# Hybrid mLSTM and Mamba-2 layer: adaLN panels moved between the up layer, the output projection and the two inner norm gaps

## What was changed

The number of panels in each of the two gaps rises from three to four (28 to 31 and 32 to 35). The up layer has 14 panels instead of 15, the output projection none instead of one, and the down layer still six. ScalarE and VectorE no longer make `w_hi` and `w_lo` of the first qk unit inside the down layer; both first qk units are done in the gap. In each gap ScalarE now rounds the next layer's first weights after the third panel's row, ahead of the fourth's.

```diff
-ADA_HEAD, ADA_GAP2, ADA_GAP3 = (4, 0, 5, 1, 6, 2, 7, 3), range(29, 32), range(33, 36)
-ADA_AFTER_UP = dict(zip((3, 7, 11, 13, 15, 17, 21, 23, 27, 29, 31, 35, 37, 39, 41), range(8, 23)))
-ADA_AFTER_DOWN = {2 * a + 1: 23 + a for a in range(6)}
-ADA_AFTER_OUT = {3: 32}
+ADA_HEAD, ADA_GAP2, ADA_GAP3 = (4, 0, 5, 1, 6, 2, 7, 3), range(28, 32), range(32, 36)
+ADA_AFTER_UP = dict(zip((3, 7, 11, 13, 17, 21, 23, 27, 29, 31, 35, 37, 39, 41), range(8, 22)))
+ADA_AFTER_DOWN = {2 * a + 1: 22 + a for a in range(6)}
+ADA_AFTER_OUT = {}
...
             for u in st.range(("down1", 0), ("down1", 2 * KD - 1)):
-                high_ahead(u, st.at["qk", 0])
+                high_ahead(u, st.at["down1", 2 * KD - 1])
...
             ada_row(fill[0])
             root(1)
-            high_ahead(fill[0], st.at["qk", 1])
             ada_row(fill[1])
             ada_row(fill[2])
+            high_ahead(fill[0], st.at["qk", 1])
+            ada_row(fill[3])
             norm_high(1, 3)
...
             root(2)
-            high_ahead(fill[0], st.at["up2", 1])
             ada_row(fill[1])
             ada_row(fill[2])
+            high_ahead(fill[0], st.at["up2", 1])
+            ada_row(fill[3])
             norm_high(2, 6)
...
-                low_ahead(u, st.at["qk", 0])
+                low_ahead(u, st.at["down1", 2 * KD - 1])
```

## What the kernel has to compute

```python
def _layer(x, c, st, p):
    mod = jax.nn.silu(c) @ p['ada_w'] + p['ada_b']            # (9 sequences, 9 * 1024)
    sh1, sc1, g1, sh2, sc2, g2, sh3, sc3, g3 = jnp.split(mod, N_MOD, axis=-1)
    u = _modulate(_rmsnorm(x, p['norm_ff1']), sh1, sc1)
    x = x + 0.5 * g1[:, None, :] * _swiglu(u, p['ff1_w1'], p['ff1_w3'], p['ff1_w2'])
    u = _modulate(_rmsnorm(x, p['norm_mix']), sh2, sc2)
    mq, mk, mv, mo, mi, mf, z, xbc, dtp, ga, gb = _split_cols(u @ p['w_in'])
...
    merged = jax.nn.sigmoid(ga) * ya + jax.nn.sigmoid(gb) * yb
    x = x + g2[:, None, :] * (merged @ p['w_out'])
    u = _modulate(_rmsnorm(x, p['norm_ff2']), sh3, sc3)
    x = x + 0.5 * g3[:, None, :] * _swiglu(u, p['ff2_w1'], p['ff2_w3'], p['ff2_w2'])
```

## Where the time went without the edit

| | before |
|---|---|
| median of 3 runs | 1364.78 us (1361.32 to 1366.56) |
| the profiled execution | 1357.09 us, span 1355.3 us |
| mean granted TensorE clock | 0.979 of full speed |
| TensorE matmul busy | 1278.2 us, 94% |
| TensorE weight load busy | 1161.7 us, 86% |
| VectorE busy | 767.9 us, 57% |
| ScalarE busy | 617.8 us, 46% |
| GpSimd busy | 216.4 us, 16% |
| DMA | 241.56 MB, 178 GB/s |
| matmuls in the chain that ended last | 57% of the span |

### Its profile

The page is one execution under the profiler, slowest core; times in us unless marked ns, Lnnn a source line. Parts: engine busy times, 40 slices in busy tenths (PEclk is TensorE's granted clock), DMA queues, the critical chain, the costliest instruction groups (busy, mean ns, idle before and its releaser), DMA issues.

```text
span 1355.3 us, 22662 instructions
## 1 busy us (share of the span) xinstructions
PE 1278.2 (94%) x9096; PEld 1161.7 (86%) x9096; DVE 767.9 (57%) x1340; ACT 617.8 (46%) x1067; POOL 216.4 (16%) x377
## 2 busy tenths in 40 slices
PE   5899999998999898999999989999999999999997
PEld 2799999997988666778998878788899979999997
DVE  1644445336874455755389676865466565545433
ACT  3433334334667454544355664554563343333342
POOL 4100000002541211111033232321410010000010
PEclk9899999998999999999999999999989999999998
DMA  9957776785332778783673435463335465444551
GB/s 306 257 187 229 234 229 197 226 244 165 124 110 94 250 263 296 253 283 119 173 218 125 139 119 166 138 210 118 116 97 156 155 198 172 141 145 136 150 148 41
DMA packets 258862, 241.56 MB, mean 178 GB/s; under 512 B 8607, under 2 KB 242479, under 8 KB 258710
## 3 DMA queue, kind: packets, MB, share of 16 engines
q1 hardware_dynamic: 249262, 211.03, 50.7%
q0 software_dynamic: 9024, 28.91, 6.1%
q10 hardware_dynamic: 472, 0.17, 0.1%
HBM read 209.88 MB, written 30.21 MB: 177 GB/s over the span
## 4 chain that ended last, share of the span: by engine, by line
PE 57%; DVE 5%; ACT 4%; issue 3%; POOL 1%; DMA 1%; ACTq 0%; DVEq 0%; POOLq 0%
PE bank L820 50%; PE aux L820 6%; ACT w_hi L1522 1%; ACT arena L1508 1%; DVE w_lo L2085 1%; PE aux L817 1%; DVE arena L2255 1%; POOL arena L789 1%; PE bank L817 0%; DMA arena<-in_state_mlstm_C 0%; DMA out_p_C<-arena 0%; ACT L1876 0%; ACT arena L1876 0%; DVE arena L2587 0%; DVE arena L2630 0%
## 5 line engine op out<-in xcount | busy, mean ns | idle before, releaser
L2085 DVE TENSOR_TENSOR w_lo<-ring,w_hi 128x1024 fp32r<-128x1024 f32 (+1 forms) x264 | 336.9, 1277 | 427.9 <-ACT w_hi L1522 427.6
L1522 ACT ACTIVATE w_hi<-ring 128x1024 fp32r<-128x1024 f32 (+1 forms) x264 | 289.4, 1097 | 554.7 <-PE bank L820 548.9
L820 PE MATMUL bank<-u_hi,w_hi 128*128 128x320 f32 x1536 | 277.7, 324 | 6.9 <-ACT u_hi L1547 5.1
L820 PEld LDWEIGHTS bank<-u_hi,w_hi 128*128 128x128 f32 x1536 | 240.5, 195 | 24.5 <-issue 18.8
L820 PE MATMUL bank<-u_lo,w_hi 128*128 128x320 f32 x1536 | 259.1, 312 | 0.0
L820 PE MATMUL bank<-u_hi,w_lo 128*128 128x320 f32 x1536 | 256.6, 309 | 0.0
L820 PEld LDWEIGHTS bank<-u_lo,w_hi 128*128 128x128 f32 x1536 | 236.6, 190 | 0.0
L820 PEld LDWEIGHTS bank<-u_hi,w_lo 128*128 128x128 f32 x1536 | 233.8, 188 | 0.0
L622 POOL TENSOR_TENSOR arena<-arena 128x320 f32<-128x320 f32 x24 | 21.0, 874 | 607.7 <-ACT arena L1534 596.7
L817 PE MATMUL aux<-ident,arena 128*128 128x128 f32 (+6 forms) x404 | 60.3, 274 | 15.9 <-ACT arena L1579 8.8
L820 PE MATMUL bank<-arena 32*128 32x128 f32 (+5 forms) x536 | 55.2, 377 | 16.5 <-issue 6.8
(11 more groups left out here) (362 smaller groups left out, 1515.4 us busy)
## 6 DMA issues: line engine op xcount, KB each, us to landing
ring<-in_w_in SPq DMA_DIRECT2D x52, 1024.0 KB, 5.1
ring<-in_ff_w SPq DMA_DIRECT2D x44, 1024.0 KB, 5.3
ring<-in_ada_w SPq DMA_DIRECT2D x36, 1024.0 KB, 7.8
ring<-in_ff_w SPq DMA_DIRECT2D x32, 704.0 KB, 4.7
arena<-in_state_mlstm_C SPq DMA_DIRECT2D x32, 512.0 KB, 4.3
out_s_C<-arena POOLq DMA_DIRECT2D x32, 512.0 KB, 4.8
ring<-in_w_pa SPq DMA_DIRECT2D x8, 1024.0 KB, 7.6
arena<-in_state_ssm SPq DMA_DIRECT2D x32, 256.0 KB, 3.4
```

The lines of the kernel that those rows point to most:

```text
L820: return nc.tensor.matmul(dst, lhs, rhs, start=first, stop=last)
L1522: nc.scalar.activation(w_hi[v.split_no % 2][:, 0:v.kc, :], panel_part(v), ACT.Copy).then_inc(S["hi_done"], 1)
L2085: V.tensor_tensor(w_lo[r][:, 0:v.kc, :], panel_part(v), w_hi[r][:, 0:v.kc, :].bitcast(FP32), ALU.subtract)\
```

## On the chip

New time over old: 1.0103, so slower.

The changed kernel takes 1376.27 us against 1364.78 us. The ratio is 1.0103, with a 95% interval of 1.0075 to 1.0130; the two medians alone would give 1.0084. One of the five executions of the changed kernel, 1576.57 us at a mean granted clock of 0.747, is no part of the ratio; the other four lie between 1374.04 and 1378.55 us. When both kernels ran once more, the ratio was 1.0081 (1.0052 to 1.0110). So the change makes the kernel 11 to 14 us slower, about 1%, and both intervals lie above 1.

The account below looks back on a forecast made before the run. TensorE was taken to bound the kernel around the change; gap delays of 12.9 to 17.9 us less 2.8 us saved gave 10 to 15 us more, likeliest 14.5 us: 1379.3 us, range 1373.5 to 1384.5 us.

Parts of the forecast that it names:

- The loop of waits: Both gaps: TensorE's third-panel transposition, ahead of the dense pair, waits for VectorE's first mod_add, behind the norm and two w_lo.
- When the pair would end: Dense pair ends at 333.2 to 335.7 us in the first gap, 6.0 to 8.5 us later; second gap 6.9 to 9.4.
- The clock: Dense pair after TensorE's idle time: granted clock 0.50 for about 5 us, which would add 2.5 us to 7.5 us.
- What was saved elsewhere: One panel fewer in the up layer and one fewer in the output projection save TensorE about 2.8 us, overlap taken off.
- ScalarE's late u_hi: In the gaps, u_hi must wait for a weight panel whose slot frees later; claimed to hide behind TensorE's wait.
- strongest way to end not slower: Third transposition not held, fourth panels fill idle time, later u_hi costs about 1 us a gap: 1364 us; same 0.04, faster 0.02.

## Looking back

### Why the prediction was right, and where its sizes were off

**The loop of waits: right, and the main cause.** The prediction said that the third of four gap panels must be transposed before the dense pair (the first two units of the next layer), that this needs the PSUM tile of the first, and that VectorE frees it only behind the norm and two w_lo (the low parts of the weight panels). In the changed kernel TensorE waits 12.1 us and 11.3 us for exactly that `mod_add`, where it waited 2.8 and 2.3 us for u_hi (the rounded input, made by ScalarE) before. The pair starts 9.8 us later in each gap, counted from the gap's first matmul. The wait alone, put into the kernel before with nothing moved, gave a ratio of 1.0133, and the parts of the trace with the gaps grew by 14.6 us; under the whole change they grew by 17.3 us less 2.7 us saved. With the first panel's mod_add done ahead of the norm in the changed kernel, those parts were only 2.7 us longer than before and the ratio 1.0052. The main cause of the slowdown is this wait: taking it away removes about 12 of the 14.6 us.

**When the pair would end: right in place, a little low in the first gap.** The forecast was 333.2 to 335.7 us in the first gap, and the transposition behind the pair came at 335.25 us. Counted from the gap's own first matmul, though, the stretch to that transposition grew from 19.4 us (307.81 to 327.20 us) to 28.1 us (307.12 to 335.25 us), 8.7 us more and just over the 6.0 to 8.5 us given (7.8 us in a second profile of the changed kernel). In the second gap the forecast was 6.9 to 9.4 us; the stretch grew from 17.6 us (1099.37 to 1116.98 us) to 26.4 us (1108.72 to 1135.14 us), 8.8 us more. VectorE was forecast to end its norm at 322.40 us, and then to need two w_lo, one mod_add and TensorE's transposition, until 325.7 us. It ended the norm at 322.60 us, and the pair started at 325.76 us. The first number is met by luck: the norm came 0.9 us later within the gap, and the gap began 0.7 us earlier.

**The clock: right in kind and near in size, but no part of the increase.** The forecast added up to 2.5 us a gap for about 5 us at the 1.2 GHz level. With 17 unused matmuls in each gap to keep TensorE busy through the wait, the granted clock stayed at 1.00 and the pair took 7.1 us in both gaps, against 9.5 and 8.6 us in the changed kernel. The lower clock thus cost 2.4 us and 1.4 us, and 1.5 and 1.4 us in a second profile. The kernel before paid it too: its clock was 0.50 from 318 to 321 us, behind a wait of 2.8 us, and its pairs took 10.6 and 9.5 us, in part at ScalarE's pace. So the changed kernel's pairs are 2.0 us shorter in sum, and what makes it slower is that they start later. The Trainium skill, page "TensorE: Matmul & The Clock Gate", section "HAM oscillation — how this bites in real kernels", tells of a kernel in which TensorE waits for DMA: the wait drops its clock, and the work behind it starts cold. The trace agrees, for a wait on VectorE: the granted clock read 1.00 up to 316 us, 0.50 from 320 us with no matmul running, 0.50 still from 328 to 331 us, and 1.00 from 331 us.

**What was saved elsewhere: right.** 2.8 us were counted for the two panels taken out. The up and down layers became 1.25 us shorter and the output projection 1.43 us, each measured from a rounding of the same weights to the first matmul of the gap, 2.7 us in all. In a second profile of the changed kernel the first of these was only 0.2 us, so a single profile does not fix it.

**ScalarE's late u_hi: not quite hidden.** The prediction put it at nothing, as hidden behind the wait. TensorE indeed did not wait for it, since it came at 318.3 us, 7 us before the pair. But VectorE did, for 1.57 us and 0.73 us, and its norm and with it the mod_add came 0.9 us and 0.8 us later within the gap. The prediction's strongest way to end not slower was that the third transposition is not held, with about 1 us a gap for the later u_hi. With the first panel's mod_add done ahead of the norm that was the case, and the later u_hi cost more: TensorE waited 5.4 us and 3.9 us for it, and the pair started 3.2 and 2.4 us later than before. So taking the wait away does not make the moved panels free.

**The size: a little high.** 1379.3 us was forecast, with a range of 1373.5 to 1384.5 us, and 1376.27 us measured; slower, which had a chance of 0.94, is what came. The first two traces differ by 18.4 us of span, the times by 11.5 us in the medians and by 14 us in the ratio of 1.0103. The gaps less the savings come to +14.6 and +14.8 us in the two profiles of the changed kernel, which the forecast's 14.5 us met; most of the rest is in the stretch of about 755 us between the output of the first gap and the output projection, which differs from run to run of one program by 2.7 us. Set on the median of before, 1364.78 us, the forecast came out 3 us above the median measured, which is about the width of that scatter.

**What is not settled.** With the first panel's mod_add done ahead of the norm the kernel was 7 us slower than before by the ratio, of which the gaps hold 2.7 us. The remaining 4 us lie in the stretch of about 755 us between the gaps, where that kernel spent 41.0 us at the lower clock against 30.7 and 34.1 us in two profiles of the kernel before. By an estimate, 8.6 us more at half speed are worth up to 4.3 us, which is what is missing. Whether a shift of a few microseconds in the middle's start brings this about or it is chance was not separated.

### What to carry to other kernels

Before putting one more item into a gap, count the buffers between the engine that makes it and the one that consumes it, and look where in the consumer's own program order the freeing instruction stands. With two buffers, two items may be left for later at no cost; a third ties the maker to everything that the consumer does first, here 12 us for two instructions that take 0.4 us together. An idle stretch on a matmul engine is no free room unless the item's whole round trip fits in it. The work behind it may run at the lower clock too (3.8 us in the two gaps here), but look at the kernel before as well before you count that as a cost of the change: here its pairs took longer still, 10.6 and 9.5 us against 9.5 and 8.6 us, behind waits of 2.8 and 2.3 us.

### What the runs showed of the hardware beyond that

Matmuls whose result nothing reads, put into time that TensorE waited through anyway, gave a ratio of 1.0051 where the changed kernel without them had 1.0103 and 1.0081: work added, time lost less. The granted clock stayed at 1.00 there although TensorE still stood idle for 2.65 us and 1.43 us behind them. Two profiles of the same, unchanged program had 30.7 and 34.1 us at the 1.2 GHz level in the stretch between its gaps, and the lengths of that stretch differed by 2.7 us, 0.2% of the whole, so one trace against one trace cannot carry a difference of that size.
